# VectorE's fetched-row work at the tail of each slab's turn in the V product of a two-layer decoder trunk

### Which function is being tuned?

```python
def block(args):
    xb, ib, gb = args
    h = jnp.einsum('md,med->me', xb, u_tab[ib])
    return jnp.einsum('me,med->md', gb * jax.nn.gelu(h, approximate=False), v_tab[ib])
```

### What was edited?

In `eight_values` on VectorE, the loop over the slab's dots or additions (`work`) moves from the head of the slab's turn to its tail, behind `split_lo`, `weigh` and `w_low`. Nothing else differs; the gates are still stored and loaded in runs of 1 KB.

```diff
                     for r in range(8):
-                        for c in range(per * r // 8, per * (r + 1) // 8):
-                            work(base + c, c % GR)
                         if not (final and r == 7):
                             split_lo(dve, it * 8 + (S_V + r + AHEAD), (S_V + r + AHEAD) % RING)
                         if not (final and r >= 5):
                             weigh(it * 8 + (r + 3), r + 3, odd, it, it2)
                         if not (final and r >= 6):
                             w_low(it * 8 + (r + 2), r + 2)
+                        for c in range(per * r // 8, per * (r + 1) // 8):
+                            work(base + c, c % GR)
```

### What does the profiler show before the change?

One profiled execution on the slowest core, in us unless ns is written; L12 is line 12 of the kernel. 1 busy time (PEld: TensorE's weight loads), 2 busy tenths in 40 slices (PEclk: granted clock), 3 DMA queues, 4 the chain that ended last, 5 costly groups with the idle time before them and its releaser, 6 DMA issues.

```text
span 3996.7 us, 62494 instructions
## 1 busy us (share of the span) xinstructions
PE 3688.9 (92%) x21058; PEld 3475.5 (87%) x21058; DVE 2812.5 (70%) x5900; ACT 1455.2 (36%) x2136; POOL 1313.6 (33%) x1052
## 2 busy tenths in 40 slices
PE   7988889999999999999889787899999999999997
PEld 5877779999999898898878776799999989989996
DVE  6245446889887888888562444478898878988884
ACT  4321123334665333333343111333356653333333
POOL 0000000213776456665000000012147754566640
PEclk9988879999999999999989888899999999999998
DMA  3200014445888999999222000134468899999981
GB/s 129 78 11 1 1 43 142 143 152 187 303 300 331 349 388 362 368 361 359 92 87 79 1 1 1 64 134 151 152 212 296 293 350 348 400 361 357 371 326 67
DMA packets 266281, 814.36 MB, mean 204 GB/s; under 512 B 24817, under 2 KB 106993, under 8 KB 262513
## 3 DMA queue, kind: packets, MB, share of 16 engines
q1 hardware_dynamic: 92592, 339.05, 24.0%
q0 software_dynamic: 73728, 268.47, 17.9%
q10 hardware_dynamic: 99776, 204.50, 14.2%
HBM read 709.16 MB, written 102.76 MB: 203 GB/s over the span
## 4 chain that ended last, share of the span: by engine, by line
PE 61%; DMA 14%; DVE 14%; issue 5%; POOL 3%; ACT 1%; DVEq 1%; SPq 0%; ACTq 0%; POOLq 0%; PEldq 0%
PE bank L376 15%; PE bank L377 15%; PE bank L378 15%; DMA gath<-slabs,rows_of 9%; DMA gath<-u_rows,rows_of 5%; PE bank L1130 4%; PE bank L956 3%; POOL gath L522 3%; DVE wlo L373 2%; PE bank L1049 1%; PE bank L399 1%; DVE acc L1689 1%; PE bank L423 1%; DVE w_lo L1655 1%; DVE act_w L1650 1%
## 5 line engine op out<-in xcount | busy, mean ns | idle before, releaser
L373 DVE TENSOR_TENSOR wlo<-raw,whi 128x1024 fp32r<-128x1024 f32 x636 | 803.1, 1263 | 446.7 <-ACT whi L366 414.5
L376 PE MATMUL bank<-act_hi,whi 128*128 128x384 f32 (+1 forms) x3008 | 1081.1, 359 | 26.0 <-DVE act_lo L443 19.4
L377 PE MATMUL bank<-act_lo,whi 128*128 128x384 f32 (+1 forms) x3008 | 1066.8, 355 | 0.0
L378 PE MATMUL bank<-act_hi,wlo 128*128 128x384 f32 (+1 forms) x3008 | 1066.3, 354 | 0.0
L366 ACT ACTIVATE whi<-raw 128x1024 fp32r<-128x1024 f32 x636 | 674.1, 1060 | 486.2 <-PE bank L378 458.3
L376 PE MATMUL bank<-w_hi,whi 128*128 128x384 f32 x2048 | 702.4, 343 | 65.0 <-DVE w_lo L1655 64.7
L514 POOL TENSOR_TENSOR onehot<-onehot,cidx 128x800 f32<-128x800 f32 x56 | 124.0, 2244 | 1818.9 <-DVEq L1538 1818.9
L377 PE MATMUL bank<-w_lo,whi 128*128 128x384 f32 x2048 | 695.4, 340 | 0.0
L378 PE MATMUL bank<-w_hi,wlo 128*128 128x384 f32 x2048 | 694.8, 339 | 0.0
L376 PEld LDWEIGHTS bank<-act_hi,whi 128*128 128x128 f32 x3008 | 570.4, 190 | 74.6 <-issue 18.8
L522 POOL DMA_INDIRECT gath<-slabs,rows_of x256 | 524.7, 2050 | 279.4 <-DVE acc L1689 235.9
(11 more groups left out here) (287 smaller groups left out, 4057.2 us busy)
## 6 DMA issues: line engine op xcount, KB each, us to landing
raw<-slabs SPq DMA_DIRECT2D x636, 512.0 KB
hidden_dram<-hst ACTq DMA_DIRECT2D x256, 192.0 KB
gates_dram<-stage ACTq DMA_DIRECT2D x24, 2048.0 KB
h_sb<-hidden_dram ACTq DMA_DIRECT2D x64, 768.0 KB
g_sb<-gates_dram ACTq DMA_DIRECT2D x32, 1536.0 KB
gath<-u_rows,rows_of POOLq DMA_INDIRECT x256
gath<-slabs,rows_of POOLq DMA_INDIRECT x256
res<-x_t SPq DMA_DIRECT2D x1, 2048.0 KB, 9.3
```

The lines of the kernel that those rows point to most:

```text
L373: nc.vector.tensor_tensor(wlo[k][:], raw[k][:], whi[k][:].bitcast(F32), ALU.subtract).then_inc(s_slab_lo, 1)
L376: nc.tensor.matmul(out, a_hi, b_hi, start=first, stop=False)
L377: nc.tensor.matmul(out, a_hi, b_lo, start=False, stop=False)
L378: return nc.tensor.matmul(out, a_lo, b_hi, start=False, stop=last)
```

### How fast was the old version?

| what | us |
|---|---|
| median of 3 runs | 3993.14 |
| lowest and highest | 3986.25, 4001.62 |
| the profiled execution, its time | 3998.52 |
| the profiled execution, its span | 3996.7 |
| PE busy in the span | 3688.9 (92%) |
| PE weight loads busy | 3475.5 (87%) |
| DVE busy | 2812.5 (70%) |
| ACT busy | 1455.2 (36%) |
| POOL busy | 1313.6 (33%) |

### What happened to the run time?

New time over old: 0.9947, so faster.

The changed kernel takes 3973.95 us in the median of six runs (3970.31 to 3978.81), against 3992.39 us for the kernel before (six runs, 3986.25 to 4001.62): a ratio of 0.9947, with a 95% interval from 0.9932 to 0.9962, or 18.4 us less. The two profiled executions, whose traces are read here, differ by more, 3969.7 against 3996.7 us of span: the one before was among the longer of its kernel, at 3998.52 us, and the one after among the shorter, at 3971.49 us.

What follows compares the result with a forecast made beforehand. The prediction took the transfer queues to bound the V product with its additions. With no instruction or byte changed and the ends within 6 us of either sign in two layers, it forecast no distinguishable change: 3990 us, between 3966 and 4012.

Steps and rivals of the forecast that it cites:

- only renames: VectorE's V-product loop: moving additions from head to tail leaves the same multiplication, subtraction and one or two additions between neighbouring splits.
- slots come free at the same spacing: V-product loop: slots for fetched rows and for raw slabs are freed at unchanged spacing after the move.
- the queues set the pace: V product with row additions: transfer engines busy 0.99 of the time, a slab taking 4.63 us.
- some 0.4 us a slab to spare: V product with additions: slack of VectorE (4.23 us a turn) and TensorE (4.24 us a slab) against 4.63 us.
- the stage's ends: First split about 1.2 us earlier, first new split after dots about 1.2 us later; within 3 us a layer, either sign.
- TensorE feels at most part of it: Additions: 63.0 us of VectorE's idle time ends with a transfer; TensorE feels at most its 30.8 us wait for w_lo.
- The cap that it read from this wait: TensorE's wait for w_lo in the additions: at most 30.8 us of VectorE's waiting for rows reaches TensorE.
- The way it named to a slower time: Slab reads, released sooner, precede gathers: 40 waits each growing 0.6 us would lose 48 us in two layers, 4041 us.
- faster by over 0.5%: Outcome class for the whole kernel's time, given a chance of 0.15.
- the class that was given 0.72: Outcome class for the whole kernel's time: within 0.5% of the kernel before.

### Why the stated range held the time and the forecast of no change missed the cause

The main cause of the 18.4 us is that the pairs of fetched rows now stand elsewhere against ScalarE's periodic loads, so that VectorE waits less for rows: 100.7 us in place of 125.5 us. ScalarE loads hidden values every four slabs and gates every eight. Even slabs carry one fetched row and odd slabs two, a pair. Work moved from the head of a turn to its tail falls between the same two splits as the next slab's work did, so the pair passes from one side of each slab to the other, while the loads of hidden values and gates keep their slabs. Four runs show it, ratios with 95% intervals. With the work left at the head and only the pattern turned to two and one, the kernel took 3976.28 us, 0.9955 (0.9940 to 0.9969). With the change kept and the pattern turned, 3987.84 us, 0.9985 (0.9975 to 0.9995). With VectorE untouched and both kinds of loads issued one slab later, 3977.35 us, 0.9963 (0.9949 to 0.9978). With the change and the later loads together, 3998.78 us, 1.0010 (1.0002 to 1.0019).

| kernel | span us | additions, layer 1 and 2, us | wait for rows us |
|---|---|---|---|
| before | 3996.7 | 410.6, 408.6 | 125.5 |
| changed | 3969.7 | 396.9, 392.5 | 100.7 |
| before, pattern turned | 3968.2 | 396.9, 391.6 | 100.1 |
| changed, pattern turned | 3992.7 | 410.6, 408.1 | 129.7 |
| before, both loads later | 3969.5 | 400.7, 398.2 | 106.4 |
| changed, both loads later | 3993.2 | 408.4, 405.7 | 127.8 |
| before, gates later | 3993.2 | 413.8, 400.8 | 125.1 |
| before, hidden values later | 4000.6 | 412.0, 411.1 | 138.6 |

The profiled executions fall into two groups, and the wait for rows tells them apart: 125 to 139 us in one, with spans from 3993 to 4001 us, and 100 to 106 us in the other, with spans from 3968 to 3970 us.

- The prediction said that the move "only renames" the additions and that slots come free at the same spacing. This step failed. It was right that between neighbouring splits there stand as many instructions on average, and it named "one or two additions", but it did not follow which slab has two: the renaming changes that. Against a second engine's loads, which are counted by slab, that is a change of phase, worth about 0.45% when it is made alone.
- It held that the queues set the pace, with the transfer engines busy for 0.99 of the time. What VectorE waited for was indeed rows, but the rate was not at a ceiling: from 1500 to 1890 us it rose from 365 to 373 GB/s.
- It gave VectorE and TensorE some 0.4 us a slab to spare. For VectorE that was too little: its turn of 4.23 us is a sum of durations, but neighbouring instructions overlap in the trace (a split of 1.22 us starts at 1603.24 us and the next instruction at 1604.38 us); in the first layer VectorE waited 63.0 us for rows over 88 slabs, 0.72 us each. For TensorE it is nearer 0.5 us: the 4.24 us a slab come from a stretch that runs past the end of the V product, and from 1905 to 1934 us, when no rows are fetched any more, ScalarE's splits, which follow TensorE, start 4.16 us apart.
- It put the stage's ends, where the first split comes earlier and the last addition later, at up to 6 us of either sign. With the place of the pairs against the loads as it was, the moved work measured 0.9985 with the pattern turned and 1.0010 with both loads later, about 6 us less and 4 us more. That term was of the right size.
- It expected that VectorE waits for rows and TensorE feels at most part of it. VectorE's wait is what moved, by 24.8 us of a span that fell by 27.0 us; TensorE's wait for the split weights fell from 30.8 to 25.4 us between 1500 and 1900 us, but a layer's additions shortened by 13.7 and 16.1 us, more than TensorE's recorded stalls did. The cap that it read from this wait, 30.8 us a layer, was not exceeded.
- The way it named to a slower time, slab reads going ahead of the gathers, did not come: the waits fell.
- The range from 3966 to 4012 us held 3973.95 us by its width, which is luck as far as the mechanism goes: the time lies 16 us under the forecast of 3990. No change that could be told from the spread was forecast, and the change can be told: the longest of the six runs after, 3978.81 us, lies below the shortest of the six before, 3986.25 us. The ratio of 0.9947 falls just inside "faster by over 0.5%", which was given 0.15; its interval (0.9932 to 0.9962) also reaches into the class that was given 0.72.

Counted slab by slab from VectorE's order of time in the first layer, the waits keep to places that the loads set. Before, the hidden values were loaded at slabs 1 and 5 of every eight and the gates at slab 6. Of the 63.0 us of waits for rows, 44.0 us stood ahead of the two rows of slab 7 and 16.9 us ahead of the two of slab 3; the pairs of slabs 1 and 5 did not wait. After the change, the place ahead of slab 7's split holds one row, which waited 6.4 us, and the pair behind that split waited 27.3 us; at slab 3's split these were 4.5 and 8.0 us. With the gates' load alone one slab later, the waits moved with it: 17.5 us ahead of slab 7's pair and 32.1 us ahead of the single row behind it, of 67.4 us in all. With the hidden values' load alone one slab later, so that it stands at slabs 2 and 6, 30.8 us stood ahead of slab 3's pair and 30.9 us ahead of slab 7's. So the waits follow both loads.

Why a pair waits longer in one of two neighbouring places stays open. Moving the gates' load alone (1.0044) or the hidden values' alone (1.0008) gave no gain, so the collision cannot be put down to one of them. That a gather lands sooner once it is issued is not shown: from 1500 to 1890 us its median time from issue to landing was 8.5 to 8.9 us in the three kernels with the gain and 8.5 to 9.3 us in the four without it whose traces hold landings.

TensorE's clock is a rival that the traces nearly rule out. From 1500 to 1890 us its granted share was 0.96 in the mean before and 0.98 after, that is, full speed (2.4 GHz) with short stretches at half of it (1.2 GHz). One of them: before, the share was 0.91 from 1530 to 1540 us, when TensorE was busy for 5.48 of the 10 us, and 0.75 in the next 10 us. But a slower TensorE reaches VectorE's turns through ScalarE, and from 1500 to 1900 us VectorE's splits waited for ScalarE 3.0 us before and 2.9 us after, while its work on the gated weights waited 0.1 us or less from 1345 to 1900 us in both kernels.

### What carries over to other kernels?

Before calling a move within a loop a mere renaming, write out the periodic pattern of the moved work beside every other period in the loop, other engines' loads included: the move may shift a phase. Where a stage waits for transfers at a busy share near 1, try the cheap shifts (turn an uneven distribution round, issue a periodic load one slab earlier or later), and test a phase by making both shifts at once, which must give the gain back. Shift both of two loads as well as each alone: here both gave the gain (0.9963) and neither alone did.

### What did the runs show of the hardware?

A busy share near 1.0 was no ceiling on bytes here: at a share of 0.99 before and 1.00 after, from 1500 to 1890 us, nearly the same mixture of transfers (gathers 46.0% and 45.7% of the bytes) ran at 365 and at 373 GB/s.

GpSimd's issue of one gather for the additions takes between 0.93 and 3.82 us. In the kernel before, GpSimd's gathers and then VectorE's work from 1599 to 1609 us:

```profile
1599.12 3.81 POOL L522 DMA_INDIRECT gath<-slabs,rows_of  x1 [0.65 <-DVE acc L1689]
1603.24 2.96 POOL L522 DMA_INDIRECT gath<-slabs,rows_of  x1 [0.30 <-issue]
1606.51 0.94 POOL L522 DMA_INDIRECT gath<-slabs,rows_of  x1 [0.31 <-issue]
1608.21 0.94 POOL L522 DMA_INDIRECT gath<-slabs,rows_of  x1 [0.76 <-DVE acc L1689]
```

```profile
1598.78 1.27 DVE L1689 SCALAR_TENSOR_TENSOR acc<-gath,hi_spare,acc 128x1024 f32<-128x1024 f32 x1
1599.97 1.22 DVE L373 TENSOR_TENSOR wlo<-raw,whi 128x1024 fp32r<-128x1024 f32 x1
1601.11 0.55 DVE L1650 TENSOR_TENSOR act_w<-h_sb,g_sb 128x384 f32<-128x384 f32 x1
1601.58 0.55 DVE L1655 TENSOR_TENSOR w_lo<-act_w,w_hi 128x384 fp32r<-128x384 f32 x1
1602.04 1.28 DVE L1689 SCALAR_TENSOR_TENSOR acc<-gath,hi_spare,acc 128x1024 f32<-128x1024 f32 x1
1603.24 1.22 DVE L373 TENSOR_TENSOR wlo<-raw,whi 128x1024 fp32r<-128x1024 f32 x1
1604.38 0.55 DVE L1650 TENSOR_TENSOR act_w<-h_sb,g_sb 128x384 f32<-128x384 f32 x1
1604.84 0.55 DVE L1655 TENSOR_TENSOR w_lo<-act_w,w_hi 128x384 fp32r<-128x384 f32 x1
1606.65 1.28 DVE L1689 SCALAR_TENSOR_TENSOR acc<-gath,hi_spare,acc 128x1024 f32<-128x1024 f32 x1 [1.26 <-DMA gath<-slabs,rows_of]
```

The long issues lie mostly where VectorE runs without a pause, and the short ones more often where it waits. Of the 124 gathers from 1500 to 1890 us, the 38 whose issue took over 2.9 us had VectorE beside them busy for 0.91 of their time in the mean (at least 0.73), and the 28 under 1 us for 0.40; but 36 issues of some 1.7 us had VectorE busy for 0.97, so its work alone does not set the length. The Trainium skill, "SBUF — State Buffer", section "Who interferes with whom", says that a VectorE instruction with two SBUF inputs contends with a GpSimd instruction that reads SBUF. The trace agrees in kind, with 0.94 us at 1608.21 us, while VectorE waits, against 3.81 us at 1599.12 us; a gather takes its row numbers from the SBUF tensor `rows_of`, and no run here took the overlap away.

This contention is not shown to be behind the gain, nor ruled out as a part of it. Over both layers the mean issue was 1898 to 1967 ns in the three kernels with the gain and 2031 to 2077 ns in four of the five others, the kernel before among them (2050 ns). But with only the gates' load later it was the shortest of all, 1884 ns, and nothing was gained.
